# Depthwise convolution in 8 phases of 16 channels for 4 phases of 32

## The chip, the cores and the metric

The kernel runs on one Trainium2 chip, on 8 of its cores with one program. No core talks to another; each has 1024 of the 8192 new frames, two of the 16 running streams, and a halo of earlier frames. The metric is the device time in microseconds (us) of the slowest core, the median of the runs.

## The reference

One inference step of an encoder with two layers, width 2048. Layer 0 is windowed attention, which the change doesn't touch. Layer 1 is a convolution module:

```
def conv_project(x, w_in):
    h = x @ w_in
    a, b, g = jnp.split(h, 3, axis=-1)
    return a * jax.nn.sigmoid(b), g

def conv_tail(u_padded, g, w_dw, b_dw, ln_g, ln_b, w_out):
    c = lax.conv_general_dilated(u_padded, w_dw[:, None, :].astype(u_padded.dtype),
                                 window_strides=(1,), padding='VALID',
                                 dimension_numbers=('NWC', 'WIO', 'NWC'),
                                 feature_group_count=CONV_CH)
    c = layer_norm(c + b_dw, ln_g, ln_b)
    return (jax.nn.silu(c) * jax.nn.silu(g)) @ w_out
```

The convolution has 31 taps over the frames and one filter for each of 2048 channels. Both layers end with x <- LayerNorm(alpha x + mixer(x)). The last 30 rows of u are an output too.

## The kernel before

**Stages.** Stage A projects and attends (lines 581 to 690 on PE); stage C multiplies by the attention's output weights and normalises (L712, `vector_tail`), and transposes the result into `x1T`; stage D is the convolution layer's input projections with the depthwise convolution between them; stage E normalises the convolution's results over the channels, gates them, multiplies by `Wk` (`cwout`) and normalises again.

**Frames in phases.** In stage D the frames stand by phase: frame 4t+s is at `[:, s, t]`. `x1T` is [128, 16, 4, 272], and the gate `G4`, the convolution's input `Ust`/`Up` (288 columns for each phase, `NU`) and its results `Cn` (280, `NC`) are laid out alike. A matmul whose partitions are 4 phases x 32 channels can then compute the 4 output phases of 32 channels from 4 input phases. Output phase s needs taps in input phase s' at distance 4j; nine matmuls j = 0 to 8 with the input shifted by j columns (`Up[..., b, j:j + NC]`) and a banded matrix [128, 128] for each j hold all 31 taps. The nine matrices are windows into one tile `E4` [128, 36, 32]. POOL builds it in `bands` (L1333), as the product of a small diagonal (`cmask`) and the taps (`wpoly`), both broadcast. There are 64 groups of 32 channels, k = 0 to 63, four for each of 16 channel tiles (ct) of 128 channels, and `NE` = 7 buffers of `E4`.

**The rearrangement.** The projections give 128 channels of a tile on 128 partitions (`Ust`), and the banded matmul wants phases x channels there. So SP stores `Ust` to DRAM (`us`, L527, 4 DMAs for each ct), waits for them (L529), and loads `Up` (L532). The results go the other way: `cst` to `cs` in DRAM (`results_out`, L512, 4 DMAs), and from there to `Cn` (`results_in`, L517, 4 DMAs). All this is in one SP queue, in the order U of ct, Up of ct, results out and in of ct-1.

**The order on PE** is written by hand in `conv_order`: for each ct the projections a, b, g over three ranges of frames (16 matmuls of 368 or 352 columns each, `project`, L729) and, from ct = 2, the four groups ("c") of ct-2 between them (`depthwise`, L741). The last tile, ct = 15, also holds the groups of ct 13 and 14 ("c" and "d") and four pieces of transposes of u's last rows ("u"); the groups 60 to 63 follow it. `depthwise(k)` waits for Up, for the band (`e_pool`) and, with two PSUM banks `pc`, for S1 of group k-2 (`s1_dve`).

**ACT and DVE for each group.** `depthwise_out` makes `cst` (L921, with bias) and the square `sq` (L924); `sums` adds the result to S1 (L1161) and the square to S2 (L1163). S1 and S2 hold the sums over the channels of a partition. At the end f32 matmuls with `pmask` (which selects a phase) sum them over the channels on the partitions, into `pR` and `pSm` (L780 to L784).

**POOL's queue in stage D**, for each ct: copy the streams' old state into `Ust` (L1348), wait for DVE's u, set the halo (L1351, `fix_pool`, on which SP's store of U waits), wait for the last g projection, issue the weights `cw` of ct+2 (L1258), and then `bands(ct - 1)`; at ct = 14 also `bands(14)`. After ct = 15 come `bands(15)`, the loads of `Wk` rows 8 to 13 (L1262, 2 DMAs of 1.5 MB), the first gating, and then the last load of `Wk` (rows 14 and 15, 1 MB), which waits until all of `Cn` is in (`c_ld`).

**Stage E** goes in nine tiles (`TILES_E`): a phase and a half of its frames each, and in the middle one of the two running streams. `scaled` (DVE, L1222 and L1225), `swish` (ACT), `gate_out` (POOL, L1385), the matmuls (L816), `vector_tail`.

## Time and profile before

| what | value |
|---|---|
| times of the runs shown | 1254.4, 1257.75, 1456.31 us; median 1257.75 |
| profiled execution, slowest core (6), span | 1257.1 us (cores 1240.0 to 1257.1); no other time of this execution is given |
| PE busy | 1135.4 us (90%), 7097 matmuls |
| DVE, ACT, POOL busy | 600.5, 447.2, 352.7 us |
| chain that ended last, by engine | PE 73%, DMA 8%, DVE 7%, issue 6%, ACT 4% |
| PE L741 (banded matmuls) in that chain | 5% |
| DMA cs<-cst and DMA Wk<-cwout in that chain | 2% and 2% |

The span runs from the first to the last instruction of a core. A busy share is a mean over stages with different limits; the chain, followed back from the last instruction, says whose time the span is made of.

### The profile page before, as it was taken

The numbers are of one execution on the slowest core, as the hardware profiler recorded it, in microseconds if no ns is written. First come the engines' busy times: TensorE is split into PE (matmuls) and PEld (weight loads), VectorE is DVE, ScalarE is ACT, GpSimd is POOL, SyncE is SP. The second block draws the span as 40 slices with busy tenths as digits, with TensorE's granted clock in tenths as the row PEclk, the third lists the DMA queues.
The fourth block names the chain that finished last, engine by engine and source line by source line (L and its number), as shares of the span: only waits on it lengthen the run. The fifth ranks groups of instructions, "written<-read, shape, count | busy, mean of one in ns | idle before, by whom it ended". The sixth has DMA issues, their size and how long they took to land.

```text
span 1257.1 us, 20870 instructions; the slowest of 8 cores (1240.0 to 1257.1 us)
## 1 busy us (share of the span) xinstructions
PE 1135.4 (90%) x7097; PEld 627.1 (50%) x7168; DVE 600.5 (48%) x1117; ACT 447.2 (36%) x928; POOL 352.7 (28%) x343
## 2 busy tenths in 40 slices
PE   2999989899899876799999999999999999739996
PEld 1554444444444333344455666666666666514442
DVE  1321257457458645386750223222233225459997
ACT  1221155255355445132231222222222222547674
POOL 1220112122122222100000354333443337224564
PEclk9999989999899887799999999999999999879998
...
GB/s 139 143 159 85 94 101 68 64 5 68 68 1 69 68 1 14 237 194 151 134 101 106 80 155 136 121 108 89 99 110 116 112 91 109 135 228 69 109 109 168
DMA packets 104307, 132.41 MB, mean 105 GB/s; under 512 B 6574, under 2 KB 93230, under 8 KB 99150
## 3 DMA queue, kind: packets, MB, share of 16 engines
...
q14 instruction: 43, 0.35, 0.1%
HBM read 172.03 MB, written 29.70 MB: 160 GB/s over the span
## 4 chain that ended last, share of the span: by engine, by line
PE 73%; DMA 8%; DVE 7%; issue 6%; ACT 4%; POOL 0%; DVEq 0%; ACTq 0%; SPq 0%; POOLq 0%
PE psA L609 24%; PE pa L729 10%; PE pb L729 9%; PE pg L729 9%; PE pC L712 8%; PE pc L741 5%; PE pE L816 3%; DMA xb<-xcat 3%; DMA cs<-cst 2%; DMA Wk<-cwout 2%; ACT P L861 1%; PE pS L626 1%; DMA x32c<-xcat 1%; DVE x32e L1012 1%; ACT P L859 1%
## 5 line engine op out<-in xcount | busy, mean ns | idle before, releaser
L609 PE MATMUL psA<-W,B 128*128 128x512 bf16 x867 | 210.8, 399 | 17.7 <-ACT B L831 11.7
L609 PEld LDWEIGHTS psA<-W,B 128*128 128x128 bf16 x896 | 88.4, 102 | 127.8 <-issue 41.0
L1333 POOL TENSOR_TENSOR E<-cmask,wpolys 128x1152 bf16<-128x1152 bf16 x64 | 133.8, 2121 | 3.0 <-PE pc L741 2.7
L609 PE MATMUL psA<-B,W 128*128 128x512 bf16 (+1 forms) x752 | 128.1, 325 | 4.5 <-DVE SG L1102 2.4
L729 PE MATMUL pa<-x1T,cw 128*128 128x368 bf16 (+1 forms) x768 | 127.2, 319 | 0.3 <-issue 0.3
L729 PE MATMUL pb<-x1T,cw 128*128 128x368 bf16 (+1 forms) x768 | 126.1, 317 | 0.0
L729 PE MATMUL pg<-x1T,cw 128*128 128x368 bf16 (+1 forms) x768 | 125.5, 316 | 0.0
L1301 POOL TENSOR_TENSOR B<-og,SG 128x256 bf16<-128x256 f32 (+1 forms) x76 | 48.0, 632 | 198.2 <-DVE og L1128 163.9
L816 PE MATMUL pE<-Wk,G 128*128 128x512 bf16 x438 | 97.8, 382 | 2.2 <-DVE x32e L1012 1.5
L712 PE MATMUL pC<-W,B 128*128 128x512 bf16 x419 | 96.1, 383 | 3.5 <-POOL B L1301 2.9
L729 PEld LDWEIGHTS pa<-x1T,cw 128*128 128x128 bf16 x768 | 75.0, 98 | 43.1 <-issue 0.4
L729 PEld LDWEIGHTS pb<-x1T,cw 128*128 128x128 bf16 x768 | 74.9, 98 | 42.7
L729 PEld LDWEIGHTS pg<-x1T,cw 128*128 128x128 bf16 x768 | 74.7, 97 | 41.5
L609 PEld LDWEIGHTS psA<-B,W 128*128 128x128 bf16 x768 | 62.9, 98 | 65.1 <-issue 9.2
L1124 DVE RECIPROCAL rD<-Dsb 128x256 f32<-128x256 f32 (+1 forms) x53 | 88.1, 1663 | 9.7 <-DVE Dsb L1113 9.6
L1161 DVE SCALAR_TENSOR_TENSOR S<-pc,bpolys,S 128x280 f32<-128x280 f32 x64 | 32.6, 509 | 115.9 <-ACT sq L924 115.5
L909 ACT ACTIVATE sig<-pb 128x368 f32<-128x368 f32 (+1 forms) x48 | 22.7, 474 | 167.7 <-PE pb L729 167.7
L741 PE MATMUL pc<-Up,E 128*128 128x280 bf16 x576 | 79.1, 282 | 3.1 <-DVE S L1161 2.9
L859 ACT ACTIVATE P<-pS,kmAs 128x256 bf16<-128x256 f32 (+1 forms) x152 | 70.4, 463 | 21.0 <-PE pS L626 19.8
L1147 DVE SCALAR_TENSOR_TENSOR Ust<-sig,pa 128x368 bf16<-128x368 f32 x32 | 17.2, 538 | 121.6 <-ACT sig L909 121.6
L1163 DVE TENSOR_TENSOR S<-S,sq 128x280 f32<-128x280 f32 x64 | 73.1, 1142 | 0.0
L816 PEld LDWEIGHTS pE<-Wk,G 128*128 128x128 bf16 x448 | 43.8, 98 | 56.4 <-issue 5.2
...
## 6 DMA issues: line engine op xcount, KB each, us to landing
cw<-cwin POOLq DMA_DIRECT2D x16, 1536.0 KB, 18.2
...
```

The source lines that it names most:

```text
L609: ins = pe.matmul(psA[c % 2][:, 0:cols], lhsT=lhsT(kk), rhs=rhs(kk), start=(kk == 0), stop=(kk == 15))
L712: ins = pe.matmul(pC[g % 6][0:m, :], lhsT=B2[:, kk, c0:c0 + m], rhs=W[:, kk, :], start=(kk == 0), stop=(kk == 15))
L729: ins = pe.matmul(phases(p[it % 2], n), lhsT=cw[ct % 2][:, kk, col * 128:(col + 1) * 128], rhs=x1T[:, kk, :, t0:t0 + n], start=(kk == 0), ...
L741: ins = pe.matmul(pc[k % 2][:, 0:NC], lhsT=E4[k % NE][:, 4 * (8 - j):4 * (8 - j) + 4, :], rhs=Up[ct % 3][:, b, j:j + NC], start=(j == 0), ...
L816: ins = pe.matmul(pE[cg][0:m, :], lhsT=h_tile(kk), rhs=Wk[kk][:, cg * 512:(cg + 1) * 512], start=(kk == 0), stop=(kk == 15))
L859: act.activation(out=P1[k % 2][:, h * n4:(h + 1) * n4], in_=pS[u % 3][:, 0:n4], func=AF.Exp, bias=kmA[:, bcol:bcol + 1], scale=0.125)
L909: act.activation(out=sig[it % 2][:, 0:n], in_=pb[it % 2][:, 0:n], func=AF.Tanh, scale=0.5).then_inc(sig_act, 1)
L1124: dve.reciprocal(out=rD[:, 0:n4], in_=Dsb[:, 0:n4]).then_inc(rcp_dve, 1)
L1161: dve.scalar_tensor_tensor(out=S1[:], in0=pc[k % 2][:, 0:NC], scalar=bpoly[:, k:k + 1], in1=S1[:], op0=OP.add, op1=OP.add).then_inc(s1_dve, 1)
L1163: dve.tensor_tensor(out=S2[:], in0=S2[:], in1=sq[k % 2][:], op=OP.add).then_inc(s2_dve, 1)
L1301: pool.tensor_tensor(out=B2[:, jj * 4:(jj + 1) * 4, qc0:qc0 + nq], in0=og[k % 2][:, 0:4 * nq].rearrange("p (g q) -> p g q", g=4), in1=SG[j ...
L1333: pool.tensor_tensor(out=E4[k % NE][:], in0=cmask[:].unsqueeze(1).broadcast_to([128, 36, 32]), in1=wpoly[:, k, :].unsqueeze(2).broadcast_t ...
```

## The change

The frames of the second layer stand in 8 phases: frame 8t+s at `[:, s, t]`. The partitions of a banded matmul are 8 phases x 16 channels; a band tile is [128, 40, 16] and holds all taps in five matrices, so a group of 16 channels takes 5 matmuls of 140 columns. There are 128 such groups, and two of them share a PSUM bank, an item "c" of `conv_order`, a `cst`, a `sq` and a semaphore step; `conv_order` is unchanged. `NE` is 9 bands of 16 channels. ACT and S1 on DVE have one instruction for each of the two groups, since the bias differs. U is stored in 8 DMAs for each ct, results go out in 4 and come in in 8, with rows of 288 and 280 bytes. `cmask` and `pmask` come from a new constant `phases`. In stage E a tile is one of the 8 phases. Cut below are the tile's sizes, the evacuation of `x1T` and the constants' layout, which change in the same way.

```diff
@@ -14,15 +14,15 @@
-NU = 288
-NC = 280
-NE = 7
+NU = 144
+NC = 140
+NE = 9
 
 GATE_BLOCKS = ((128, 512), (640, 512), (1152, 128))
 
 W_ORDER = (4, 5, 6, 0, 7, 1, 8, 2, 9, 3)
 
-RANGES = ((0, 92), (92, 92), (184, 88))
...
+    us = [nc.dram_tensor("us%d" % i, [128, 8, NU], BF, kind="Internal").ap() for i in range(2)]
+    cs = [nc.dram_tensor("cs%d" % i, [8, 128, NC], BF, kind="Internal").ap() for i in range(2)]
 
 
...
+    x1T, p = sb("x1T", [128, 16, 8, 136], BF, oB1)
     sq, m2 = [], []
...
         Ust.append(t)
-    wpoly, p = sb("wpolys", [128, 64, 36], BF, p)
+    pmask, _ = sb("pmask", [128, 8, 128], F32, p)
+    wpoly, p = sb("wpolys", [128, 128, 40], BF, p)
+    assert p <= oW + 49152
+    Cn, pe0 = sb("Cn", [128, 16, 8, NC], BF, base)
+    E4, p = [], pe0
+    for i in range(NE):
+        t, p = sb("E4_%d" % i, [128, 40, 16], BF, p)
+        E4.append(t)
     cst = []
     for i in range(8):
-        t, p = sb("cst%d" % i, [128, NC], BF, p)
+        t, p = sb("cst%d" % i, [128, 2, NC], BF, p)
         cst.append(t)
-    pcst = p
-    assert p <= oW + 49152
...
@@ -507,15 +509,16 @@
             for b in range(4):
                 sp.wait_ge(c_act, 4 * ct + b + 1)
                 if ct >= 2 and b == 0:
-                    sp.wait_ge(c_ld[ct % 2], 64 * (ct // 2))
+                    sp.wait_ge(c_ld[ct % 2], 128 * (ct // 2))
                 k = (4 * ct + b) % 8
-                sp.dma_start(out=cs[ct % 2][b], in_=cst[k][:]).then_inc(c_st[k], 16)
+                sp.dma_start(out=cs[ct % 2][2 * b:2 * b + 2].rearrange("g p t -> p g t"), in_=cst[k][:]).then_inc(c_st[k], 16)
 
         def results_in(ct):
             for b in range(4):
                 sp.wait_ge(c_st[(4 * ct + b) % 8], 16 * (ct // 2 + 1))
-                sp.dma_start(out=Cn[32 * b:32 * b + 32, ct, :, :],
-                             in_=cs[ct % 2][b].rearrange("(s c) t -> c s t", s=4)).then_inc(c_ld[ct % 2], 16)
+                for g in (2 * b, 2 * b + 1):
+                    sp.dma_start(out=Cn[16 * g:16 * g + 16, ct, :, :],
+                                 in_=cs[ct % 2][g].rearrange("(s c) t -> c s t", s=8)).then_inc(c_ld[ct % 2], 16)
 
...
                 sp.wait_ge(up_ld[(ct - 2) % 3], 16 * ((ct - 2) // 3 + 1))
-            for b in range(4):
-                sp.dma_start(out=us[ct % 2].rearrange("(s c) b t -> b c s t", s=4)[b],
-                             in_=Ust[ct % 2][32 * b:32 * b + 32, :, :]).then_inc(us_st[ct % 2], 16)
-            sp.wait_ge(us_st[ct % 2], 64 * (ct // 2 + 1))
+            for b in range(8):
+                sp.dma_start(out=us[ct % 2].rearrange("(s c) b t -> b c s t", s=8)[b],
+                             in_=Ust[ct % 2][16 * b:16 * b + 16, :, :]).then_inc(us_st[ct % 2], 16)
+            sp.wait_ge(us_st[ct % 2], 128 * (ct // 2 + 1))
             if ct >= 3:
...
@@ -568,15 +571,15 @@
         load_xe(1)
 
         sp.wait_ge(ut_act, 4)
-        for s in range(4):
+        for s in range(8):
             t0 = 1 if s < 2 else 0
-            r0 = 4 * t0 + s - 2
-            sp.dma_start(out=nc_p[r0:30:4, :], in_=ut_sb[16 * s + t0:16 * s + 8, :]).then_inc(ut_st, 16)
+            r0 = 8 * t0 + s - 2
+            sp.dma_start(out=nc_p[r0:30:8, :], in_=ut_sb[8 * s + t0:8 * s + 4, :]).then_inc(ut_st, 16)
             for b in range(2):
-                sp.dma_start(out=nc_s[b, 14 + s:30:4, :], in_=ut_sb[16 * s + 8 + 4 * b:16 * s + 12 + 4 * b, :]
+                sp.dma_start(out=nc_s[b, 14 + s:30:8, :], in_=ut_sb[8 * s + 4 + 2 * b:8 * s + 6 + 2 * b, :]
                              ).then_inc(ut_st, 16)
         load_xe(2)
-        sp.wait_ge(ut_st, 192)
+        sp.wait_ge(ut_st, 384)
         sp.dma_start(out=lnBe[:], in_=plbd[1]).then_inc(lnb_ld, 16)
...
@@ -734,12 +737,14 @@
             ct, b = k // 4, k % 4
             if b == 0:
                 pe.wait_ge(up_ld[ct % 3], 16 * (ct // 3 + 1))
-            pe.wait_ge(e_pool, k + 1)
             if k >= 2:
                 pe.wait_ge(s1_dve, k - 1)
-            for j in range(9):
-                ins = pe.matmul(pc[k % 2][:, 0:NC], lhsT=E4[k % NE][:, 4 * (8 - j):4 * (8 - j) + 4, :],
-                                rhs=Up[ct % 3][:, b, j:j + NC], start=(j == 0), stop=(j == 8))
+            for g in (2 * k, 2 * k + 1):
+                pe.wait_ge(e_pool, g + 1)
+                for j in range(5):
+                    ins = pe.matmul(pc[k % 2][:, NC * (g % 2):NC * (g % 2) + NC],
+                                    lhsT=E4[g % NE][:, 8 * (4 - j):8 * (4 - j) + 8, :],
+                                    rhs=Up[ct % 3][:, g % 8, j:j + NC], start=(j == 0), stop=(j == 4))
             ins.then_inc(conv_pe, 1)
 
...
@@ -773,15 +778,20 @@
         for b in range(4):
             depthwise(60 + b)
 
-        pe.wait_ge(s2_dve, 65)
+        pe.wait_ge(const_dve, 3)
+        pe.wait_ge(s2_dve, 66)
         pe.wait_ge(sg_act, 48)
         pe.wait_ge(ut_act, 4)
         for s in range(4):
-            pe.matmul(pR[s][:, 0:256], lhsT=pmask[:, s, :], rhs=S2[:, 0:256], start=True, stop=True)
-            pe.matmul(pR[s][:, 256:512], lhsT=pmask[:, s, :], rhs=S1[:, 0:256], start=True, stop=True).then_inc(sum_pe, 1)
-        for s in range(4):
-            pe.matmul(pSm[:, s, 0, :], lhsT=pmask[:, s, :], rhs=S2[:, 264:280], start=True, stop=True)
-            ins = pe.matmul(pSm[:, s, 1, :], lhsT=pmask[:, s, :], rhs=S1[:, 264:280], start=True, stop=True)
+            for half in range(2):
+                lo = 128 * half
+                pe.matmul(pR[s][:, lo:lo + 128], lhsT=pmask[:, 2 * s + half, :], rhs=S2[:, 0:128], start=True, stop=True)
+                ins = pe.matmul(pR[s][:, 256 + lo:384 + lo], lhsT=pmask[:, 2 * s + half, :], rhs=S1[:, 0:128],
+                                start=True, stop=True)
+            ins.then_inc(sum_pe, 1)
+        for s in range(8):
+            pe.matmul(pSm[:, s, 0, :], lhsT=pmask[:, s, :], rhs=S2[:, 132:140], start=True, stop=True)
...
@@ -918,11 +928,15 @@
             act.wait_ge(conv_pe, k + 1)
             if k >= 8:
                 act.wait_ge(c_st[k % 8], 16 * (k // 8))
-            act.activation(out=cst[k % 8][:], in_=pc[k % 2][:, 0:NC], func=AF.Identity, bias=bpoly[:, k:k + 1], scale=1.0)
+            for g in range(2):
+                act.activation(out=cst[k % 8][:, g, :], in_=pc[k % 2][:, NC * g:NC * g + NC], func=AF.Identity,
+                               bias=bpoly[:, 2 * k + g:2 * k + g + 1], scale=1.0)
             if k >= 2:
                 act.wait_ge(s2_dve, k)
-            act.activation(out=sq[k % 2][:], in_=pc[k % 2][:, 0:NC], func=AF.Square, bias=bpoly[:, k:k + 1],
-                           scale=1.0).then_inc(c_act, 1)
+            for g in range(2):
+                ins = act.activation(out=sq[k % 2][:, NC * g:NC * g + NC], in_=pc[k % 2][:, NC * g:NC * g + NC],
+                                     func=AF.Square, bias=bpoly[:, 2 * k + g:2 * k + g + 1], scale=1.0)
+            ins.then_inc(c_act, 1)
 
         for ct in range(16):
...
@@ -1036,16 +1050,10 @@
     def vector_engine():
         dve.wait_ge(ident_ld, 16)
         dve.tensor_copy(out=identb[:], in_=ident32[:])
-        for s in range(4):
-            dve.memset(pmask[:, s, :], 0.0)
-            dve.tensor_scalar(out=cmask[32 * s:32 * s + 32, :], in0=ident32[32 * s:32 * s + 32, 32 * s:32 * s + 32],
-                              scalar1=0.5, scalar2=None, op0=OP.mult)
         dve.memset(epst[:], EPS)
         dve.memset(onesb[:], 2.0).then_inc(const_dve, 1)
-        dve.wait_ge(const_dve, 1)
-        for s in range(4):
-            ins = dve.memset(pmask[32 * s:32 * s + 32, s, :], 1.0)
-        ins.then_inc(const_dve, 1)
+        dve.wait_ge(const_ld, 160)
+        dve.tensor_copy(out=cmask[:], in_=phase_c[:, 0:16]).then_inc(const_dve, 1)
 
         rv = [rtmp[:, j, :].rearrange("p (h d) -> p h d", d=8) for j in range(4)]
...
@@ -1158,11 +1166,20 @@
             dve.wait_ge(c_act, k + 1)
             if k >= 1:
                 dve.wait_ge(s2_dve, k + 1)
-            dve.scalar_tensor_tensor(out=S1[:], in0=pc[k % 2][:, 0:NC], scalar=bpoly[:, k:k + 1], in1=S1[:],
-                                     op0=OP.add, op1=OP.add).then_inc(s1_dve, 1)
+            for g in range(2):
+                cols = slice(NC * g, NC * g + NC)
+                ins = dve.scalar_tensor_tensor(out=S1[:, cols], in0=pc[k % 2][:, cols],
+                                               scalar=bpoly[:, 2 * k + g:2 * k + g + 1], in1=S1[:, cols],
+                                               op0=OP.add, op1=OP.add)
+            ins.then_inc(s1_dve, 1)
             dve.tensor_tensor(out=S2[:], in0=S2[:], in1=sq[k % 2][:], op=OP.add).then_inc(s2_dve, 1)
 
         for ct in range(16):
+            if ct == 12:
+
+                dve.wait_ge(e_pool, 64)
+                dve.tensor_copy(out=pmask[:], in_=phase_c[:, 16:24].unsqueeze(2).broadcast_to([128, 8, 128])
+                                ).then_inc(const_dve, 1)
             for part, r in conv_order(ct):
                 if part == "b":
                     if ct == 0 and r == 2:
@@ -1178,6 +1195,10 @@
                     sums(r)
         for b in range(4):
             sums(60 + b)
+        dve.wait_ge(s1_dve, 64)
+        dve.wait_ge(s2_dve, 65)
+        dve.tensor_tensor(out=S1[:, 0:NC], in0=S1[:, 0:NC], in1=S1[:, NC:2 * NC], op=OP.add)
+        dve.tensor_tensor(out=S2[:, 0:NC], in0=S2[:, 0:NC], in1=S2[:, NC:2 * NC], op=OP.add).then_inc(s2_dve, 1)
 
 
...
@@ -1196,30 +1217,31 @@
             if n >= 2:
                 dve.wait_ge(h_pool, 4 * (n - 1))
             if TILES_E[n] is None:
-                for s in range(4):
-                    dve.tensor_tensor(out=z[:, :, 16 * s:16 * s + 16], in0=Cn[:, :, s, 264:280],
-                                      in1=rs[:, s, :].unsqueeze(1).broadcast_to([128, 16, 16]),
-                                      op=OP.mult).then_inc(zm_dve, 1)
+                for s in range(8):
+                    ins = dve.tensor_tensor(out=z[:, :, 8 * s:8 * s + 8], in0=Cn[:, :, s, 132:140],
+                                            in1=rs[:, s, :].unsqueeze(1).broadcast_to([128, 16, 8]), op=OP.mult)
+                    if s % 2:
+                        ins.then_inc(zm_dve, 1)
                 dve.wait_ge(zm_dve, 4 * (n + 1))
-                for s in range(4):
-                    dve.tensor_tensor(out=z[:, :, 16 * s:16 * s + 16], in0=z[:, :, 16 * s:16 * s + 16],
-                                      in1=mrs[:, s, :].unsqueeze(1).broadcast_to([128, 16, 16]),
-                                      op=OP.subtract).then_inc(zs_dve, 1)
+                for s in range(8):
+                    ins = dve.tensor_tensor(out=z[:, :, 8 * s:8 * s + 8], in0=z[:, :, 8 * s:8 * s + 8],
+                                            in1=mrs[:, s, :].unsqueeze(1).broadcast_to([128, 16, 8]), op=OP.subtract)
...
@@ -1327,11 +1349,11 @@
 
         def bands(ct):
 
-            for k in range(4 * ct, 4 * ct + 4):
+            for k in range(8 * ct, 8 * ct + 8):
                 if k >= NE:
-                    pool.wait_ge(conv_pe, k - NE + 1)
-                pool.tensor_tensor(out=E4[k % NE][:], in0=cmask[:].unsqueeze(1).broadcast_to([128, 36, 32]),
-                                   in1=wpoly[:, k, :].unsqueeze(2).broadcast_to([128, 36, 32]),
+                    pool.wait_ge(conv_pe, (k - NE) // 2 + 1)
+                pool.tensor_tensor(out=E4[k % NE][:], in0=cmask[:].unsqueeze(1).broadcast_to([128, 40, 16]),
+                                   in1=wpoly[:, k, :].unsqueeze(2).broadcast_to([128, 40, 16]),
                                    op=OP.mult).then_inc(e_pool, 1)
 
...
@@ -1343,12 +1365,12 @@
         for ct in range(16):
             U = Ust[ct % 2]
             if ct >= 2:
-                pool.wait_ge(us_st[ct % 2], 64 * (ct // 2))
+                pool.wait_ge(us_st[ct % 2], 128 * (ct // 2))
             for b in range(2):
-                pool.tensor_copy(out=U[:, :, 264 + 12 * b:272 + 12 * b],
-                                 in_=stT[:, ct, 32 * b:32 * b + 32].rearrange("p (s t) -> p s t", s=4))
+                pool.tensor_copy(out=U[:, :, 132 + 6 * b:136 + 6 * b],
+                                 in_=stT[:, ct, 32 * b:32 * b + 32].rearrange("p (s t) -> p s t", s=8))
             pool.wait_ge(u_dve, 3 * ct + 3)
-            pool.tensor_scalar(out=U[:, :, 0:8], in0=U[:, :, 0:8], scalar1=hv[:, 0:1], scalar2=1.0, op0=OP.mult,
+            pool.tensor_scalar(out=U[:, :, 0:4], in0=U[:, :, 0:4], scalar1=hv[:, 0:1], scalar2=1.0, op0=OP.mult,
                                op1=OP.mult).then_inc(fix_pool, 1)
...
@@ -1445,14 +1468,19 @@
             for g in range(4):
                 sinkl[p, j * 4 + g] = sink[(2 * j + p // 64) * 4 + g]
     wd = np.asarray(conv_w_dw, f)[0]
-    wpoly = np.zeros((4, 32, 64, 36), f)
-    for s in range(4):
-        for jj in range(36):
+    wpoly = np.zeros((8, 16, 128, 40), f)
+    for s in range(8):
+        for jj in range(40):
             tap = 30 + s - jj
             if 0 <= tap <= 30:
-                wpoly[s, :, :, jj] = wd[tap].reshape(64, 32).T
-    wpoly = wpoly.reshape(128, 64 * 36)
-    bpoly = np.ascontiguousarray(np.tile(np.asarray(conv_b_dw, f)[0].reshape(64, 32).T, (4, 1)))
+                wpoly[s, :, :, jj] = wd[tap].reshape(128, 16).T
+    wpoly = wpoly.reshape(128, 128 * 40)
+    bpoly = np.ascontiguousarray(np.tile(np.asarray(conv_b_dw, f)[0].reshape(128, 16).T, (8, 1)))
+    phases = np.zeros((8, 16, 24), f)
+    for s in range(8):
+        phases[s, :, 0:16] = 0.5 * np.eye(16, dtype=f)
+        phases[s, :, 16 + s] = 1.0
+    phases = phases.reshape(128, 24)
     lay = lambda v: np.ascontiguousarray(np.asarray(v, f)[0].reshape(16, 128).T)
     clg, clb = lay(conv_ln_g), lay(conv_ln_b)
```

## Rows read from the trace of the kernel before

**Rows 1.** Windows: us; PE, PEld, DVE, ACT, POOL busy (instructions); clock; DMA share; GB/s.

```profile
646.00:1064.00 418.00, 415.75 (x2825) 273.58 (x2826) 124.91 (x212) 99.15 (x211) 159.92 (x127) 1.00 0.74 111
```

**Rows 2.** Chain of waits, channel tiles 4 and 5: start us, us, what.

```profile
748.96 2.49 PE pa L729 x16
...
766.08 1.08 PE pc L741 x9
...
775.39 2.49 PE pa L729 x16
```

**Rows 3.** Timelines of PE and PEld, stage A: start us, us, what.

```profile
202.15 1.07 PE L609 MATMUL psA<-B,W 128*128 128x128 bf16 x16
203.14 0.40 PE L626 MATMUL pS<-B,KT 64*128 64x256 bf16 x4
...
276.10 0.65 PEld L680 LDWEIGHTS psQ<-identb,t 128*128 128x128 bf16 x8
```

**Rows 4.** Groups by line and form: busy us, mean ns | idle before, releaser.

```profile
L1333 POOL TENSOR_TENSOR E<-cmask,wpolys 128x1152 bf16<-128x1152 bf16 x64 | 133.8, 2121 | 3.0 <-PE pc L741 2.7
...
L1163 DVE TENSOR_TENSOR S<-S,sq 128x280 f32<-128x280 f32 x64 | 73.1, 1142 | 0.0
...
L741 PEld LDWEIGHTS pc<-Up,E 128*128 128x128 bf16 x576 | 55.4, 97 | 21.4 <-issue 5.0
...
L1161 DVE SCALAR_TENSOR_TENSOR S<-pc,bpolys,S 128x280 f32<-128x280 f32 x64 | 32.6, 509 | 115.9 <-ACT sq L924 115.5
...
L921 ACT ACTIVATE cst<-pc,bpolys 128x280 bf16<-128x280 f32 x64 | 31.6, 494 | 72.5 <-PE pc L741 72.5
...
L849 ACT ACTIVATE tg<-psA 128x128 f32<-128x128 f32 x16 | 4.7, 293 | 5.4 <-DVE SG L1102 5.3
```

**Rows 5.** DMA, 640 to 1060 us (issues: us to landing); SP's timeline, tile 6.

```profile
q1 hardware_dynamic: 25970, 17.64, 19.3%
...
cw<-cwin POOLq DMA_DIRECT2D x15, 1536.0 KB, 18.1
us<-Ust SPq DMA_DIRECT2D x60, 72.0 KB, 8.6
...
cs<-cst SPq DMA_DIRECT2D x52, 70.0 KB, 3.1
...
803.78 2.32 SPq L527 DMA_DIRECT2D us<-Ust  x4
816.34 0.34 SPq L532 DMA_DIRECT2D Up<-us  x1
```

**Rows 6.** Timeline around the stage's end, then the chain there.

```profile
1047.32 10.66 DVE L1163 TENSOR_TENSOR S<-S,sq 128x280 f32<-128x280 f32 x1
...
1060.48 1.77 SPq L527 DMA_DIRECT2D us<-Ust  x4
...
1071.74 1.61 POOL L1262 DMA_DIRECT2D Wk<-cwout  x2
...
1075.95 1.24 PE L741 MATMUL pc<-Up,E 128*128 128x280 bf16 x9 [0.35 <-DVE S L1161]
...
1079.05 1.24 PE L741 MATMUL pc<-Up,E 128*128 128x280 bf16 x9 [0.35 <-DVE S L1161]
...
1081.80 21.52 SPq L517 DMA_DIRECT2D Cn<-cs  x8
...
1063.89 1.09 PE pc L741 x9
...
1078.30 23.71 DMA cs<-cst
...
1106.74 20.54 DMA Wk<-cwout
```

**Rows 7.** POOL's timeline at the stage's start; DMA issued from 749 to 750 us.

```profile
671.02 0.35 POOL L1348 COPY Ust<-stT 128x32 bf16<-128x32 bf16 x2 [23.78 <-DMA wpolys<-wpoly]
...
cw<-cwin POOLq DMA_DIRECT2D x1, 1536.0 KB, 23.8
```

116 lines of the change are left out of this document (57 added, 59 removed).

## The prediction

> **What bounds the kernel now.** I read the stages first, by windows. From 646 to 1064 us (the convolution's projections, with the banded matmuls between them) PE is busy 415.8 of 418 us at clock 1.00, and DMA's share is 0.74 [rows 1]: what leaves PE's stream there leaves the time, if nothing else is late. Next the chain of waits inside this stage: a channel tile lasts 26.43 us (748.96 to 775.39), and a depthwise group of 9 matmuls of 280 columns holds 1.08 us of it [rows 2]. Last the stage's end, which isn't PE's. From 1078.30 the chain is the store cs<-cst (23.71 us), then the loads into Cn, then the weights Wk<-cwout (20.54 us), because that last weight load waits for all of Cn [rows 6]. A store of 70 KB lasts 24 us because two weight loads of 1.5 MB were issued at 1071.74: cs and Cn crawl behind them, eight Cn issues in 21.52 us [rows 6]. So the change has a part on PE that is worth its full price, and a tail that is set by when POOL can issue those weight loads.
>
> **The matmuls.** 576 of 280 columns become 640 of 140. The nearest rows are the gate's matmuls of 128 columns: 16 of them from 202.15 to the next at 203.14, 62 ns each [rows 3]. The 12 columns more are 5 ns at 2.4 GHz, so 67 ns, and ten take 0.67 us against 1.08: 0.41 less. Bounds: the weight loads of eight transposes take 0.65 us, the last itself 0.10, so they are 79 ns apart [rows 3, 4], ten take 0.79 and the gain is 0.29; 140 columns with little beside them (0.61) gain 0.47. I take 0.41, from the row nearest in width and form. It counts for the 54 groups (k = 0 to 53) inside the projections: **-22.1** (-15.7 to -25.4). A tile then lasts 24.8. The last ten groups stand under the tail.
> The Trainium skill (TensorE: Matmul & The Clock Gate, Back-to-back issue gap) gives a stream of weight load and matmul about 81 ns at 128 columns. By that (estimate: 86 ns at 140) ten take 0.86 us and the gain is 54 x 0.22 = 11.9; the gate's 62 ns speak against it here.
>
> **Band building on POOL.** 64 of 1152 elements at 2121 ns [rows 4] become 128 of 640: by elements 1.18 us, and I take 1.25 for a fixed part in each (up to 1.4). Per tile 10.0 us for 8.5, of 24.8: covered. c0 starts 5 us into a tile and needs two bands, which POOL begins some 2 us into it: just covered, 0 (up to 0.2 a tile, in the high bound). DVE's sum of the squares takes 1142 ns in the mean [rows 4] and once 10.66, while bands run on POOL [rows 6]: it is held up to the end of a run of bands. That will be 1.5 us longer per tile, with 3 us before the next sums. Cost there 0; in the tail it counts.
>
> **ACT and DVE.** Each group has 4 ACT instructions for 2 (494 ns each now, 293 at 128 columns) and 3 on DVE for 2 (509 and the sum) [rows 4]: hidden under the projections for 54 groups. In the last ten PE waits for DVE, two groups in 3.10 us (1075.95 to 1079.05) [rows 6]. That loop loses 0.41 us on PE and gains about as much on ACT and DVE: no change, so no gain there either.
>
> **Small DMA rows.** U, the results out and the results in move the same bytes in twice the packets (560 and 576 B become 280 and 288), U and Cn in twice the DMAs. SP's queue has 25970 packets, 19.3% of 16 engines over 420 us, so 50 ns each [rows 5]. 24576 more of half the size cost between nothing and 77 us of 16 engines; I take a third, a DMA share of 0.80 for 0.74. cw lands in 18.1 us, of a tile of 24.8 then, U's store in 8.6 [rows 5]; both grow by 2 to 5. Up is issued at 816.34 [rows 5] for the c0 at 833 (tiles start at 748.96 + 26.43 n), 17 us before; of this some 9 stay, landing included. Cost 0 in the steady tiles. Two places have no such cover. The band weights grow from 576 to 1280 KB; POOL already waits 23.78 us for them and issues cw for tile 2 after them [rows 7]: **+1** (0 to 3). And cw for tile 5, issued at 749.6 behind the first part of Wk, takes 23.8 us [rows 7]: it lands at 773.4 for a start at 775.39 [rows 2]. Tiles 2 to 4 take 12 x 0.41 = 4.9 us out ahead of that start, while this queue's bytes stay and it starts 1.6 earlier: **+3** (0 to 8).
>
> **The tail.** Nine bands are kept for 7, but they hold 4.5 groups. Of `bands(14)` the last three now wait for c2 and c3 of tile 15, which start at 1063.89 [rows 6] (call it T), and POOL's fix of U stands behind them in its queue. So: three bands from T+1 to T+4.8, copies and fix to T+5.6, U's stores from T+5.9 (now 1060.48, T-3.4 [rows 6]), eight issues of 0.44 us for four. Up of tile 15 lands at about T+15.5, and groups 60 to 63 start at T+16.6 (now T+10.5). Eight more bands fill POOL to T+15.7 at least; the ring makes them wait for groups 57 to 59 too, whose sums DVE can't give while bands run: T+17.8. Then come the two weight loads, now at T+7.85: 10 later. The results still land when these have, about 30 us after their issue, and six Cn issues follow in place of three: 11 later in all, and the last weight load with it. **+11**. Bounds: if the results get out ahead of those loads, Cn is complete by T+36 instead of T+42, and 6 come back; that is rival C, and short of it the cost is at least 4. If DVE is held through every band and each Cn load crawls, it is 18.
>
> **The rest.** Two small DVE sums and twice as many f32 matmuls for the means lie under the 20 us of waiting for Cn. In the last stage the sample tile has 16 DVE instructions for 8, twice the fixed part of each: **+1** (0 to 2). 24 stores of the state for 12 push two SP loads back 5 us, less than they come early. pmask at tile 12 is one DVE instruction beside PE: 0.
>
> **Sum:** -22.1 + 1 + 3 + 11 + 1 = -6.1. The profiled span is 1257.1 us, the median of the runs 0.65 above it: 1257.75 - 6.1 = **1252**. By the bounds: -25.4 + 0 + 0 + 4 + 0 gives 1236, -15.7 + 3 + 8 + 18 + 2 gives 1273.
>
> **Rivals.** "Within 2%", about what a measurement of this kernel can tell from no change, is 1232.6 to 1282.9.
> A. The time goes with the weight loads, not with the columns, and the change doesn't do what it says: 97 ns a load [rows 4] with no overlap make a group 0.97 us, a gain of 54 x 0.11 = 5.9. 1257.75 - 5.9 + 16 = 1268. For it: 640 loads for 576. Against: the 62 ns of rows 3.
> B. Slower: SP's loop sets the tiles. In each tile SP issues Cn, then U's stores, waits for them, issues Up, then the results out, and waits for those. From the first of U's stores at 803.78 to Up at 816.34 are 12.6 us [rows 5], while four Cn loads and four stores go out beside cw, 1.6 us each. Sixteen take 25; with Up, four issues and 3.1 us for the results [rows 5] the loop has 30.6 us. If only the end of cw limits them it has 22.5. Above 24.8 it uses up the 7 us that Up has to spare over 11 tiles, and it passes the 2% at 28.3. With 29.5, between this and its upper end, it costs 11 x 4.7 - 7 = 45: about 1296. For it: DMA is at 0.74 already. Against: cw lands in 18.1, and what is behind it then goes quickly.
> The Trainium skill (DMA: Bandwidth & Descriptors, Specifications) asks for 512 B or more and names read-modify-write below it. That rule speaks against this change and would feed rival B; no row here shows a store this short.
> C. The cheap tail: -25.4 on PE, -6 in the tail, +3 for the weights: 1229. For it: the results may pass the weight loads now that these come later. Against: POOL issues them at about T+18, and the last results come at T+23.
>
> **Numbers.** Forecast case 0.60 (1236 to 1273), A 0.10, B 0.17 (0.15 of it beyond 2%), C 0.13 (0.08 beyond 2%). Faster 0.08, same 0.77, slower 0.15. The range 1235 to 1280 leaves out most of B and half of C.
>
> **What will show it.** Right: a group pair's ten matmuls hold 0.65 to 0.70 us in the chain and a tile 24.8 us; PE waits once for cw near tile 5; the two Wk loads are issued some 18 us after c2 of tile 15, and Cn is complete 53 us after it. Wrong: PE waits for Up in tile after tile (B), ten matmuls hold 0.9 us or more (A), or the results land before the weights (C). Most in doubt is the tail's +11, since it joins POOL's order, DVE's hold-ups and two DMA queues.

## The result, and the profile after

The changed kernel takes **1284.47 us** (median of 6 runs, 1273.48 to 1419.58) beside 1256.77 for the kernel before on the same chip: ratio 1.0185, 95% interval 1.0122 to 1.0248. Run again on another chip it has 1270.07 us, ratio 1.0133 [1.0106, 1.0159]. In some runs the cores of one die are slowed for whatever kernel; the ratios leave such runs out and the medians don't, so that 1284.47 has two of them in it (1370.70 and 1419.58), and the median of the other four is 1276.6. The prediction was 1252 in 1235 to 1280, with 0.15 for slower by 2%. It was wrong: it forecast a gain of 6 us, and the kernel is slower, by 1.3 to 1.9%.

The profiled execution has a span of 1290.7 us on its slowest core (2); the cores lie between 1253.2 and 1290.7, before between 1240.0 and 1257.1. First the page's chain by engine, and the groups that answer to [rows 4]:

```profile
PE 61%; DMA 15%; DVE 6%; ACT 6%; issue 6%; SPq 5%; POOL 1%; DVEq 0%; ACTq 0%; POOLq 0%
...
L1355 POOL TENSOR_TENSOR E<-cmask,wpolys 128x640 bf16<-128x640 bf16 x128 | 159.9, 1281 | 7.6 <-PE pc L745 7.3
...
L1171 DVE SCALAR_TENSOR_TENSOR S<-pc,bpolys,S 128x140 f32<-128x140 f32 x128 | 40.7, 359 | 166.5 <-ACT sq L937 166.3
...
L745 PE MATMUL pc<-Up,E 128*128 128x140 bf16 x640 | 53.7, 236 | 32.6 <-DMA Up<-us 17.4
```

PE had 73% of the chain before, DMA 8%: what PE gave up, transfers and their queue took, and more. PE now waits 17.4 us for `Up` (all waits on core 2). Next the chain on core 1, from the first group in tile 5 into the last range (compare [rows 2]; start us, us, what):

```profile
776.57 0.77 PE pc L745 x10
777.34 2.49 PE pg L732 x16
779.84 2.64 PE pa L732 x16
782.47 0.61 PE pc L745 x10
783.09 2.64 PE pb L732 x16
785.72 2.64 PE pg L732 x16
788.36 0.61 PE pc L745 x10
788.97 2.39 PE pa L732 x16
```

Ten matmuls of 140 columns hold 0.61 us, and nine of 280 held 1.08. But the middle range's 16 matmuls take 2.64 us where the same 368 columns took 2.49 before and still do in the first range. A tile is 3 x (2.49 + 2.64 + 2.39) + 4 x 0.61 = 25.0 us, where 3 x (2.49 + 2.49 + 2.39) + 4 x 0.61 would be 24.55. Now core 2, windows of 50 us that answer to [rows 1] (same columns), and its chain:

```profile
750.00:800.00 50.00, 38.09 (x252) 24.03 (x251) 7.35 (x22) 9.69 (x28) 21.41 (x22) 0.86 1.01 125
800.00:850.00 50.00, 50.00 (x372) 32.87 (x370) 12.36 (x36) 15.11 (x44) 22.55 (x22) 1.00 0.67 89
```
```profile
731.40 16.26 DMA us<-Ust
...
749.85 24.09 DMA cs<-cst
...
782.85 8.10 DMA Up<-us
791.30 1.32 PE pc L745 x10
792.63 4.42 PE pg L732 x16
```

The first part of `Wk` (2.5 MB) was issued at 724.4 and landed at 764.5. Behind it a store of U takes 16 us and a store of results 24 (the middle values were 8.6 and 3.1 before [rows 5]); SP waits for both in order, and the `Up` of tiles 2 and 3 come late. PE is idle for 12 us of these 50, and the granted clock is 0.86 over them: right after a wait 16 matmuls take 4.42 us, not 2.49. So this wait cost more than its length.

Later tiles of core 2, in SP's timeline (start us, us, queue, what, times issued):

```profile
860.96 0.34 SPq L535 DMA_DIRECT2D Up<-us  x1
...
870.78 6.83 SPq L520 DMA_DIRECT2D Cn<-cs  x8
877.76 4.89 SPq L530 DMA_DIRECT2D us<-Ust  x8
888.56 0.34 SPq L535 DMA_DIRECT2D Up<-us  x1
...
916.31 0.34 SPq L535 DMA_DIRECT2D Up<-us  x1
...
942.27 0.34 SPq L535 DMA_DIRECT2D Up<-us  x1
```

From one `Up` to the next are 27.6, 27.8 and 26.0 us, while PE's tile is 25.0: SP's loop is longer than the tile here, as rival B said, and once it has used up what `Up` had to spare, PE waits again (5.8 us at 1030 on this core). Only cores 2 and 3 do this.

Last the stage's end on core 1, where c2 of tile 15 starts at T = 1045.03: POOL, SP, and the chain (compare [rows 6]):

```profile
1045.95 3.90 POOL L1355 TENSOR_TENSOR E<-cmask,wpolys 128x640 bf16<-128x640 bf16 x3 [7.26 <-PE pc L745]
...
1050.36 0.28 POOL L1373 TENSOR_SCALAR Ust<-Ust,hvs 128x32 bf16<-128x32 bf16 x1
1050.62 10.60 POOL L1355 TENSOR_TENSOR E<-cmask,wpolys 128x640 bf16<-128x640 bf16 x8
1061.18 1.61 POOL L1284 DMA_DIRECT2D Wk<-cwout  x2
...
1050.77 3.65 SPq L530 DMA_DIRECT2D us<-Ust  x8
...
1059.97 4.45 SPq L520 DMA_DIRECT2D Cn<-cs  x8
1064.57 24.02 SPq L514 DMA_DIRECT2D cs<-cst  x8
```
```profile
1063.89 22.42 DMA Cn<-cs
...
1087.15 7.29 DMA cs<-cst
...
1099.43 20.80 DMA Wk<-cwout
```

The fix of U stands behind the last three bands, the weight loads go out at T+16.2, and the `Cn` loads of tile 13, issued just ahead of them, take 22.42 us. The results of tile 15 need the DRAM buffer that those loads still read, and the first of them leaves only at 1086.70. `Cn` is complete at 1098.90, T+53.9.

**Where the time went.** Three stretches of every core, from the traces: stage D from its first projection to its last a projection; the tail from there until `Cn` is complete; and the rest to the end. Means over the eight cores, us (least and most in brackets):

| kernel | stage D | tail | rest |
|---|---|---|---|
| before | 406.5 (406.0 to 407.7) | 48.4 (45.3 to 52.4) | 149.6 |
| after, first profile | 401.2 (392.8 to 419.4) | 69.8 (63.9 to 74.5) | 153.0 |
| after, other chip | 395.5 (388.6 to 401.8) | 66.1 (61.3 to 70.7) | 153.5 |

Stage D gave back 5 to 11 us in the mean, the tail cost 18 to 21, and the rest 3 to 4. The cores, which were 1.7 us apart in stage D before, are 13 to 27 apart now, and the metric is the slowest.

### The profile page after: what moved, and what is told of

Read it like the earlier page. It is cut to its first block, busy times and chain, and to the rows that moved or that the text cites. A ratio compares the mean times of both kernels' runs of the same rounds, so it can differ in the third digit from the quotient of the medians.

```text
span 1290.7 us, 21589 instructions; the slowest of 8 cores (1253.2 to 1290.7 us)
## 1 busy us (share of the span) xinstructions
PE 1128.0 (87%) x7193; PEld 618.0 (48%) x7264; DVE 581.1 (45%) x1181; ACT 465.7 (36%) x1056; POOL 376.7 (29%) x407
## 4 chain that ended last, share of the span: by engine, by line
PE 61%; DMA 15%; DVE 6%; ACT 6%; issue 6%; SPq 5%; POOL 1%; DVEq 0%; ACTq 0%; POOLq 0%
PE psA L612 23%; PE pC L715 7%; PE pg L732 6%; DMA cs<-cst 6%; PE pa L732 6%; PE pb L732 6%; PE pE L826 5%; DMA us<-Ust 3%; SPq L530 2%; DMA Cn<-cs 2%; PE pc L745 2%; ACT P L871 1%; SPq L520 1%; DMA Up<-us 1%; DMA x32c<-xcat 1%
## 5 line engine op out<-in xcount | busy, mean ns | idle before, releaser
L1355 POOL TENSOR_TENSOR E<-cmask,wpolys 128x640 bf16<-128x640 bf16 x128 | 159.9, 1281 | 7.6 <-PE pc L745 7.3
L732 PE MATMUL pg<-x1T,cw 128*128 128x368 bf16 (+1 forms) x768 | 133.3, 328 | 0.0
L1171 DVE SCALAR_TENSOR_TENSOR S<-pc,bpolys,S 128x140 f32<-128x140 f32 x128 | 40.7, 359 | 166.5 <-ACT sq L937 166.3
L745 PE MATMUL pc<-Up,E 128*128 128x140 bf16 x640 | 53.7, 236 | 32.6 <-DMA Up<-us 17.4
L826 PEld LDWEIGHTS pE<-Wk,G 128*128 128x128 bf16 x448 | 44.1, 99 | 57.9 <-issue 7.1
L871 ACT ACTIVATE P<-pS,kmBs 128x256 bf16<-128x256 f32 (+1 forms) x152 | 71.1, 468 | 0.0
L853 ACT ACTIVATE t<-psA 128x512 f32<-128x512 f32 x46 | 27.5, 597 | 119.3 <-PE psA L612 116.5
```

Of the source, the lines that this page charges most:

```text
L732: ins = pe.matmul(phases(p[it % 2], n), lhsT=cw[ct % 2][:, kk, col * 128:(col + 1) * 128], rhs=x1T[:, kk, :, t0:t0 + n], start=(kk == 0), ...
L745: ins = pe.matmul(pc[k % 2][:, NC * (g % 2):NC * (g % 2) + NC], lhsT=E4[g % NE][:, 8 * (4 - j):8 * (4 - j) + 8, :], rhs=Up[ct % 3][:, g % ...
L826: ins = pe.matmul(pE[cg][0:m, :], lhsT=h_tile(kk), rhs=Wk[kk][:, cg * 512:(cg + 1) * 512], start=(kk == 0), stop=(kk == 15))
L853: act.activation(out=t32[r % 2][:], in_=psA[c % 2][:], func=AF.Copy).then_inc(proj_act, 1)
L871: act.activation(out=P2[k % 2][:, h * n4:(h + 1) * n4], in_=pS[u % 3][:, 256:256 + n4], func=AF.Exp, bias=kmB[:, bcol:bcol + 1], scale=0.1 ...
L1171: ins = dve.scalar_tensor_tensor(out=S1[:, cols], in0=pc[k % 2][:, cols], scalar=bpoly[:, 2 * k + g:2 * k + g + 1], in1=S1[:, cols], op0=O ...
```

## The experiments

All ratios are to the kernel before on the same chip, with the 95% interval. The experiments ran on three chips, so a difference between two ratios is less sure than each of them. Stage D and tail are the stretches of the table above, in means over the cores.

**1. The matmuls alone**, in the kernel before (four of the nine band matrices are left out, so its results lack taps; the work on PE is that of the changed kernel):

```diff
-            for j in range(9):
-                ... matmul(pc[k % 2][:, 0:NC], ..., rhs=Up[ct % 3][:, b, j:j + NC], start=(j == 0), stop=(j == 8))
+            for lo in (0, 140):
+                for j in range(5):
+                    ... matmul(pc[k % 2][:, lo:lo + 140], ..., rhs=Up[ct % 3][:, b, lo + j:lo + j + 140], ...)
```


> The kernel before with ten matmuls of 140 columns in place of nine of 280 in each group, in two halves of the PSUM bank; bands, DMAs, ACT, DVE and POOL as before. Four of the nine band matrices are left out, so the convolution lacks taps. Theory (the gain on PE is real and the loss is elsewhere): ten matmuls hold 0.61 us in the chain as in the changed kernel, a tile lasts 24.5 us, the last projection comes 54 x 0.47 = 25 us earlier, the tail keeps its length: 1232 to 1236 us. Rival (the time saved on PE is lost to transfers that have less cover, cw for tile 5 first): 1240 to 1250.

Measured: 0.9815 [0.9797, 0.9832], 1229.48 us. Its chain on core 1:

```profile
772.84 2.49 PE pa L729 x16
775.33 0.62 PE pc L742 x10
```

Stage D 381.5 us (25.0 less), tail 48.0. So the price of the matmuls was real and came through whole: 54 x (1.08 - 0.61) = 25.4. What made the kernel slower is not the banded matmuls.

**2. The small DMA rows alone**, in the kernel before: U's and the results' rows in halves of 288 and 280 B, `us` and `Cn` in eight DMAs.

```diff
-                sp.dma_start(out=us[ct % 2]...[b], in_=Ust[ct % 2][32 * b:32 * b + 32, :, :])
+                for h in range(2):
+                    sp.dma_start(out=us[ct % 2]...[b][:, :, 144 * h:144 * h + 144],
+                                 in_=Ust[ct % 2][32 * b:32 * b + 32, :, 144 * h:144 * h + 144])
```


> The kernel before with only the transfers changed: U, the results out and the results in go in rows of 288 and 280 bytes, U and Cn in 8 DMAs a tile for 4, the results out in 4 with 256 rows. Nothing is left out. Theory (the small rows alone cost, in the tail most): tiles stay at 26.4 us, Cn is complete 5 to 12 us later after the last group, 1262 to 1270 us, and some cores wait for Up near tile 3. Rival (the DMAs are innocent, POOL's order makes the loss): 1257 us and Cn complete 20 to 26 us after the last group as before.

**3. The number of DMAs alone**: eight of 16 partitions for four of 32, rows whole.

```diff
+                for h in range(2):
+                    lo = 16 * h
+                    sp.dma_start(out=us[ct % 2]...[b][lo:lo + 16], in_=Ust[ct % 2][32 * b + lo:32 * b + lo + 16, :, :])
```


> The kernel before with U's stores and Cn's loads in 8 DMAs of 16 partitions for 4 of 32, rows whole (576 and 560 bytes), the results out as before. Nothing is left out. Theory A (the number of DMAs costs, through SP's issues and one turn for each beside the weights): most of the 19 us that the kernel with small rows lost, 1266 to 1270 us. Theory B (the number of packets costs): 1252 to 1258 us.

Measured: small rows 1.0156 [1.0130, 1.0182]; count alone 1.0036 [1.0026, 1.0046]. The queue of these transfers on core 1, 640 to 1060 us, in packets, MB and share of 16 engines: before, small rows, count alone, one line of each kernel:

```profile
q1 hardware_dynamic: 27022, 18.15, 17.3%
```
```profile
q1 hardware_dynamic: 49856, 17.66, 22.3%
```
```profile
q1 hardware_dynamic: 27856, 18.42, 18.4%
```

22834 packets more take 5.0% of 420 us on 16 engines, 21 us. They cost time in two places: the tail is 55.1 us for 48.4, and stage D is 410.0 in the mean. Five cores have 406.1 to 406.3 there, as before; the other three wait once for the `Up` of tile 3, in tile 5 behind the first part of `Wk`, and the slowest (420.2) waits 10.0 us. In the steady tiles no core waits. The count alone leaves stage D at 406.0 and the tail at 49.2. It is the length of the rows, not the number of DMAs, that costs most of it.

**4. Equal ranges**: the second and third range of frames start at multiples of 8, in the changed kernel (bounds of buffers and slices follow).

```diff
-RANGES = ((0, 46), (46, 46), (92, 44))
+RANGES = ((0, 48), (48, 48), (96, 40))
```


> The changed kernel with ranges of 48, 48 and 40 frames for 46, 46 and 44: the same columns in all, each range starting at a multiple of 96 bytes in x1T where the middle one now starts at 92. Theory (the middle range's 16 matmuls last 2.64 us for 2.49 because of where its short rows start): 384 columns take 2.60 us in both ranges, a tile 24.55 us for 24.95, and the time falls by 5 to 7 us against the changed kernel. Rival (any row of 46 to 48 elements read in 8 pieces costs this, or it is something else on PE): the middle range stays 0.15 us over the first, no change.

Measured: 1.0101 [1.0083, 1.0119]. On core 1:

```profile
806.64 2.60 PE pb L732 x16
809.24 0.61 PE pc L745 x10
809.85 2.60 PE pg L732 x16
...
826.43 2.17 PE pg L732 x16
```

384 columns take 2.60 us, 6.8 ns a column in 16 matmuls, as the 368 of the first range do at 2.49. The range that started at frame 46 had 7.2. A row of `x1T` there starts 92 B into its phase; at 96 B the loss is gone. It isn't the rows' length, as the first range has the same 46 frames; which starts are slow beside this one, no run shows. The tile falls from 25.0 to 24.6, an estimated 6 us over 16 tiles; stage D fell by 3.7 us in the mean (391.8 for 395.5), the time by 0.3%.

**5. U's fix first**: the last three bands of tile 14 stand behind the copies and the fix of tile 15.

```diff
-                bands(14)
+                bands(14, 0, 5)
+        bands(14, 5, 8)
```


> The changed kernel with POOL's last three bands of tile 14 moved behind the fix of U of tile 15. Theory (the fix stands behind bands that wait for c2 and c3, so U and Up of tile 15 are late): the fix comes some 9 us earlier, PE doesn't wait for Up before group 60, the results of tile 13 go out and in before the weight loads start, and Cn is complete 10 us or more earlier: 8 to 14 us off the changed kernel. Rival (the end is set by the two weight loads of 1.5 MB alone, which POOL issues when all bands are done): Cn is complete at most 3 us earlier, time as the changed kernel's.

Measured: 1.0064 [1.0046, 1.0082], the best single repair: 0.7%, some 9 us. The tail is 56.1 us (66.1 in the changed kernel on the other chip).

**6. Weight loads behind Cn(13).**

```diff
         pool.wait_ge(g_pe, 48)
         pool.wait_ge(up_ld[0], 96)
+        pool.wait_ge(c_ld[1], 896)
         load_cout(2, Wk9[:, 0:3, :], 8, 11)
```

> The changed kernel with one wait more: POOL issues the two weight loads of 1.5 MB only when the results of tile 13 are in Cn. Theory (the tail is long because Cn's loads of tile 13 crawl beside these weights, and the stores of tile 15 wait for them, as they use the same buffer in DRAM): the loads of tile 13 land within 5 us, tile 15's stores aren't held, and although the weights start 3 to 6 us later Cn is complete 28 us after the last group for 34: 3 to 6 us off the changed kernel. Rival (the results always land when the weights have): Cn is complete later by as much as the weights start later, the time grows by 3 to 5 us.

**7. A DRAM buffer `cs` for every tile** instead of two, so that the results of tile 15 don't wait for the `Cn` loads of tile 13.

```diff
-                if ct >= 2 and b == 0:
-                    sp.wait_ge(c_ld[ct % 2], 128 * (ct // 2))
-                sp.dma_start(out=cs[ct % 2][2 * b:2 * b + 2]..., in_=cst[k][:])
+                sp.dma_start(out=cs[ct][2 * b:2 * b + 2]..., in_=cst[k][:])
```

> The changed kernel with a buffer of its own in DRAM for the results of each tile, so that no store waits for loads of two tiles before. Theory (this wait holds SP for some 20 us in the tail): tile 15's results are stored at once behind tile 14's, Cn is complete 28 to 30 us after the last group for 34, 4 to 6 us off. Rival (they then crawl beside the weights instead and land at the same time): within 2 us of the changed kernel.

Measured: 1.0127 [1.0101, 1.0154] and 1.0115 [1.0093, 1.0138], tails of 65.0 and 64.3. Neither can be told from the changed kernel's 1.0133. In 6 POOL waits 11.0 us for `Cn` of tile 13 before it issues the weights (core 1), so the weights lost what the results may have gained; what took the place of the wait that 7 removes isn't shown.

**8. Repairs 4, 5 and 7 together.**

> The changed kernel with three edits together: ranges of 48, 48 and 40, the fix of U of tile 15 ahead of the last bands of tile 14, and a buffer in DRAM for each tile's results. Theory (three separate costs that add): against the changed kernel -6 for the ranges, -10 for the order, -3 for the buffers: 1.2 to 1.9% under the changed kernel, about level with the kernel before. Rival (the order and the buffers take away the same wait): -12 in all, 0.5% above the kernel before.

Measured: 1.0002 [0.9985, 1.0019]. Stage D 388.9, tail 55.3. The three gains add (0.3, 0.7 and 0.2% for 1.3, of which the 0.2 alone can't be told from nothing), and the kernel is back where it was; the 2% of experiment 1 is still missing. In the trace of core 0 two places are left: PE waits 8.7 us for the `Up` of tile 2, behind the first part of `Wk`, and the tail is 7 us over before's.

```profile
PE pc L743 <- DMA Up<-us: 9.9, 2, 8.7
```

**9. The changed kernel again**, for the chip of the next three.

> The changed kernel as it is, on the chip of the next three, so that they have it beside them. Every theory: 1.014 to 1.020 of the kernel before, some 1272 to 1278 us.

Measured 1.0133 [1.0106, 1.0159], as told above.

**10. The last weight loads ahead of the last bands**, in the kernel of 8.

```diff
-        bands(14, 5, 8)
-        bands(15)
         pool.wait_ge(g_pe, 48)
         pool.wait_ge(up_ld[0], 96)
         load_cout(2, Wk9[:, 0:3, :], 8, 11)
         load_cout(3, Wk9[:, 3:6, :], 11, 14)
+        bands(14, 5, 8)
+        bands(15)
```


> The kernel with equal ranges, the fix ahead of the last bands and a results buffer per tile (1.0002 before), and in it the rest of the output weights (Wk, blocks 8 to 13) is asked for as soon as Up(15) has landed, ahead of the last four bands of tile 14 and of bands(15), not behind them. Theory 1 (the tail is set by the order of the transfers: the burst of Wk that starts late holds the last results and their way back to cs): the burst starts 5 to 7 us earlier and ends so much earlier, and the tail shortens by as much: 1248 to 1251 us. Rival (the small rows of results and Cn are slow by themselves, whatever runs beside them): Cn(15) then only lies more fully in the burst, and the time is 1256 within 2 us.

Measured: 1.0053 [1.0032, 1.0073], slower than 8. My edit made a stall: POOL waits for Up(15) with eleven bands behind it.

```profile
POOL Wk L1282 <- DMA Up<-us: 10.5, 1, 10.5
```

The last banded matmul comes 38.5 us after the last a projection for 26.3 (means over the cores), and `Cn` is then complete 16 to 21 us later for 25 to 31. The transfers were out of the way earlier, as expected, and the bands took it back.

**11. The same, and the first part of `Wk` in five loads of one block.**

```diff
-                if ct == 2:
-                    load_cout(0, Wk0[:], 0, 5)
+                if ct in (3, 5, 7, 9, 11):
+                    i = (ct - 3) // 2
+                    load_cout(0, Wk0[:, i:i + 1, :], i, i + 1)
```


> The same, and the first part of Wk (blocks 0 to 4, one transfer group of 2.5 MB that is asked for at tile 2) in five loads of one block each at tiles 3, 5, 7, 9 and 11. Theory 1 (PE's wait of some 9 us for Up near tile 4 and the late cw of tile 5 are the small rows behind that burst): the wait goes, tiles 3 to 5 take 24.6 us each as the others do, and the time is 5 to 9 us under the run before this one, some 1240 to 1245 us. Rival (the DMA engines are near their limit in every tile of this stage, with 0.85 of their time taken): the wait is only spread, each of five tiles is 1 to 2 us longer, and the time is the same within 2 us.

Measured: 1.0025 [1.0002, 1.0048]. The stall of 10 is in it too; stage D falls to 382.5 us on five of the eight cores, and core 4, where PE waits for `Up` in four tiles (8.3 us at 888), has 398.2.

**12. The results issued from ACT's queue**, in the kernel of 8.

```diff
-            for b in range(4):
-                sp.wait_ge(c_act, 4 * ct + b + 1)
-                sp.dma_start(out=cs[ct]..., in_=cst[k][:])
+            act.wait_ge(c_act, k + 1)
+            act.dma_start(out=cs[ct]..., in_=cst[k % 8][:])
```

> The kernel with equal ranges, the fix ahead of the last bands and a results buffer per tile (1.0002 before), and in it the results of the depthwise convolution leave from ACT's queue and not from SP's. Theory 1 (the DMA engines' time is what is short, not the issuing queue): the same within 3 us, 1254 to 1259. Rival (SP's program, in which a late row of one step holds the loads of the next, sets tiles on some cores, as in the second rival of the prediction): PE's waits for Up past tile 6 go and the time falls by 5 us or more. Loss: ACT's evictions wait for its own issues, at most 4 of some 0.1 us a tile.

Measured: 1.0037 [1.0022, 1.0052]. SP freed of four issues and their waits gains nothing, and stage D is 397.7 for 388.9: on six cores PE now waits 3.1 to 13.6 us for the `cw` of tile 5, for which no core waits in 8. The wait has moved from one transfer to another, so in those tiles it isn't SP's queue alone that is short.

**13. The last weight loads between the second and third band of tile 15**, in the kernel of 8.

```diff
-        bands(15)
+        bands(15, 0, 2)
         pool.wait_ge(g_pe, 48)
         pool.wait_ge(up_ld[0], 96)
         ...
+        bands(15, 2, 8)
```


> The kernel with equal ranges, the fix ahead of the last bands and a results buffer per tile (1.0002 before), and in it the last loads of the output weights (Wk, blocks 8 to 13) are asked for between the second and the third band of tile 15, not behind the eighth. POOL has then two bands' time (2.6 us) of cover while it waits for Up(15), where the run that put the loads ahead of all the last bands had none and lost 12 us there. Theory 1 (in the tail the results and their way back crawl because the burst of Wk starts late and ends late): the loads start 6 to 8 us earlier, the last band matmul 0 to 3 us later, Cn lands 3 to 6 us earlier: ratio 0.995 to 0.998. Rival (the tail's length is the sum of its bytes, in whatever order): within 0.15% of 1.0002.

Measured: 1.0003 [0.9993, 1.0014]. The loads start earlier, the last banded matmul comes 31.5 us after the last a projection for 26.3, and `Cn` is complete 24.1 us after that for 29.0: 55.6 for 55.3. That fits the rival: in 8, 10, 11 and 13 the tail stays at 55 to 59 us. But in 10, 11 and 13 the earlier loads also held up bands, so that a gain with both early isn't ruled out.

**14. Only the first part of `Wk` spread**, in the kernel of 8 (the diff of 11).

> The same kernel with its tail as it was, and only the first part of Wk (blocks 0 to 4) in five loads of one block at tiles 3, 5, 7, 9 and 11 in place of one of 2.5 MB at tile 2. Theory 1 (what the small rows cost in tiles 2 to 5 is that they stand behind that burst): stage D is 5 to 8 us shorter on the cores that have no other wait, and nothing else changes: ratio 0.994 to 0.997. Rival (the DMA engines' time is short everywhere): some cores wait for Up at tiles 7 to 11 in place of tile 4, and the slowest core gains nothing: 1.000 to 1.002.

**15. Both 13 and 14.**

> Both of these edits together. If each stands for its own stretch, the gains add: 0.990 to 0.994, some 1241 to 1246 us, under both kernels. If they take from the same thing, it is no better than the better of the two.

Measured: 0.9976 [0.9949, 1.0002] and 0.9975 [0.9948, 1.0001]. In 15 stage D is 382.5 to 383.4 us on all eight cores, 24.6 us a tile and 1 to 2 us over experiment 1. PE's waits of core 0 in the second layer no longer have `Up` among them:

```profile
PE pc L743 <- DVE S L1169: 8.1, 4, 5.5
PE pE L814 <- DMA Wk<-cwout: 7.9, 1, 7.9
```

So the wait in tiles 4 and 5 was the burst of 2.5 MB: in none of 14, 15 and 16 does PE wait there. But the profile of 14, one of its longer executions (1266.11 us), has the rival's outcome: cores 4 to 7 have 382.5 us, and cores 0 to 3 wait for `Up` in later tiles (13.1 us at 888 and 10.3 at 998 on core 0) and have 393.7 to 410.8. Spreading the burst ends the early wait, and leaves a loop that is too long on some cores in some executions. Of the 6 us that stage D gained in 15 some 3 show in the time; the tail is 57.9 us there, 2.6 longer than in 8. The interval reaches 1.0001: level with before, not shown faster.

**16. As 15, in ten loads of half a block.**

> As the one before, with the first part of Wk in ten loads of half a block (1024 columns) at tiles 3 to 12. Theory 1 (a burst costs by its length, as the small rows wait behind it): no tile waits for Up any more, on no core; 1 to 4 us under the one before. Rival (the bytes and rows of each tile are the limit, and halves only bring more packets): the same within 2 us, or slower.

Measured: 0.9973 [0.9946, 0.9999]. The same as 15: bursts of half the size bring nothing more. Core 6 of its profile has 15.8 us of waits for `Up` and a stage D of 409.7, so the theory that no core waits any more fails.

## Why the prediction was wrong

**The matmuls, -22.1: right in kind, low in size.** 0.61 us for a pair of groups, 61 ns a matmul, gives -25.4, the bound I had set. Rival A is out. The 81 ns that the Trainium skill (TensorE: Matmul & The Clock Gate, Back-to-back issue gap) gives for a weight load with a matmul at 128 columns don't hold for these: the trace has 61 ns at 140 columns.

**A term that wasn't in the sum: +6 to +7 by the tile, +4 in the time.** I read the diff of the ranges as a change of names, since the matmuls kept their 368 columns. Their second range moved from byte 184 of a row to byte 92, and ran 6% slower (experiment 4). None of the rows that I showed gives the size, but the part "cost of every moved address" was missing.

**Small rows, 0 in the steady tiles and +3 at tile 5: the step that failed first.** "Cost 0 in the steady tiles" took the loop from one core of before, and behind the burst I looked for the wait at `cw` alone. `cw` of tile 5 was late by 1.8 to 5.5 us on three cores and not at all on five, inside my 0 to 8. But the same burst of weights held U's stores and results, and through SP's order the `Up` of tiles 2 and 3; PE waited there on seven of the eight cores, and lost clock after it. For the burst plus SP's order I had priced one transfer of three. By means over the cores stage D lost 395.5 - 382.7 - 6 = 7 us to it on the other chip (8 against 15, the direct comparison, has 6.2), more on the first, where rival B ran on two cores: SP's loop at 26.0 to 27.8 us, between my 22.5 and 30.6. I gave B one chance for all cores; it decides core by core, and the slowest counts. The share of the engines' time rose more than forecast as well: 0.12 on core 1 (0.64 to 0.76), not 0.06. The +1 for the larger band weights doesn't show: no core has a wait of PE for them in the first tiles. The Trainium skill (DMA: Bandwidth & Descriptors, Specifications) asks for 512 B or more in a transfer for full rate; experiments 2 and 3 agree, with 1.56% for 280 and 288 B rows in twice the DMAs and 0.36% for the number of DMAs alone. The read-modify-write that it names no run here can show.

**The tail, +11: the order on POOL was right, the transfers weren't.** Bands at T+1, fix at T+5.3 (T+5.6 forecast), loads at T+16.2 (T+17.8), `Cn` complete at T+53.9 (T+53). The forecast looks exact, and yet the term was 17.7 to 21.4 us, over its bound of 18 on the first chip. That the moment came out is in part luck. I had set it against core 6 of before, where `Cn` was complete at T+42; core 1 had T+36.5, and the cores of after lie at T+54 to T+64 on the first chip. Of the 17.7 us, experiment 5 takes back 10: that is POOL's order, and my 10. The other 7 are small rows in the burst, as experiment 2 shows without any other edit (+6.7). I had +1 for six `Cn` issues in place of three, counting issues where the rows' own time was the cost. Experiments 10 and 13 moved the burst and didn't win these 7 back. The split is by subtraction across kernels and chips.

**Stage E, +1: the rest of the span grew by 3 to 4** (153.0 and 153.5 for 149.6). Experiments 1 and 2 leave it at 149.4 and 149.7, so it belongs to neither. The traces show most of it in the tile of the running streams, where DVE is busy almost without a gap; core 0, before and after:

```profile
1145.77 1.40 DVE L1200 TENSOR_TENSOR zt<-Cn,rs 128x256 f32<-128x256 bf16 x4
1147.28 3.16 DVE L1205 TENSOR_TENSOR zt<-zt,mrs 128x256 f32<-128x256 f32 x4
```
```profile
1161.92 3.62 DVE L1221 TENSOR_TENSOR zt<-Cn,rs 128x128 f32<-128x128 bf16 x8
1165.64 3.59 DVE L1227 TENSOR_TENSOR zt<-zt,mrs 128x128 f32<-128x128 f32 x8
```

The same elements take 7.2 us in 16 instructions for 4.6 in 8, 2.6 more, of the 3.1 by which the rest of core 0 grew. So the term was the right one, priced at 1 with a bound of 2. No experiment took it apart.

**The rest.** The bands took 1281 ns for the 1250 that I estimated, and were covered on most cores; three cores of the first profile wait once for a band in stage D, 1.9 to 4.4 us. ACT's and DVE's extra instructions were covered as well. Rival C fell: the results didn't pass the weights.

**The sum.** Other chip, slowest core (1) against core 6 of before: start -0.4, stage D -5.9, tail +17.4, rest +1.8, together 12.9, and the spans are 1270.0 and 1257.1. I had -18, +11 and +1. The two executions are from different chips, so this sum says where the time went and not how sure each part is. The sign went with two terms, each some 7 us for transfers with small rows beside a burst, one for a row's start, and a spread between cores that a forecast from one core can't have.
